# Rotating halves for rotary position embedding: a TensorE product with a permutation in place of a VectorE shuffle

**Profiler page.** One profiled execution on the slowest core, in us unless ns is written; L12 is line 12 of the kernel. 1 busy time (PEld: TensorE's weight loads), 2 busy tenths in 40 slices (PEclk: granted clock), 3 DMA queues, 4 the chain that ended last, 5 costly groups with the idle time before them and its releaser, 6 DMA issues.

```text
span 1634.0 us, 24948 instructions
## 1 busy us (share of the span) xinstructions
PE 1540.4 (94%) x9458; PEld 1033.2 (63%) x9458; DVE 746.6 (46%) x1630; ACT 553.5 (34%) x1255; POOL 35.8 (2%) x108
## 2 busy tenths in 40 slices
PE   6999999989999899998999999998999889998997
PEld 4576876655655555565588876466575356556985
DVE  2123344421522421442467755334456356675676
ACT  0242143322422422353211343223234455555034
POOL 0000000000000000000000000000000011111000
PEclk9999999989999999999999999999999999999999
DMA  9200020220310320320234521221211300000543
GB/s 381 84 26 14 14 91 14 85 94 30 130 67 24 130 78 13 130 78 13 100 119 159 185 87 52 76 61 43 65 52 59 122 20 1 27 10 20 173 156 134
DMA packets 55238, 131.49 MB, mean 80 GB/s; under 512 B 6032, under 2 KB 27792, under 8 KB 53776
## 3 DMA queue, kind: packets, MB, share of 16 engines
q1 hardware_dynamic: 55120, 129.89, 22.6%
HBM read 119.77 MB, written 10.09 MB: 79 GB/s over the span
## 4 chain that ended last, share of the span: by engine, by line
PE 80%; DVE 8%; issue 6%; ACT 4%; DMA 1%; SPq 0%; POOL 0%; DVEq 0%; ACTq 0%; POOLq 0%
PE proj L1221 19%; PE mixed L1221 16%; PE mixed L1171 4%; PE mixed L1205 4%; PE turned L1322 4%; PE turned L1338 4%; PE proj L1205 3%; PE scores L1171 3%; PE scores L1300 2%; PE scores L1303 2%; ACT vstage L2056 2%; ACT work L2056 1%; PE scores L1221 1%; PE scores L1477 1%; PE mixed L1208 1%
## 5 line engine op out<-in xcount | busy, mean ns | idle before, releaser
L1221 PE MATMUL proj<-hT,weights 128*128 128x512 f32 (+1 forms) x848 | 345.3, 553 | 9.8 <-DVE yT L1627 4.0
L1221 PE MATMUL mixed<-hT,weights 128*128 128x512 f32 (+1 forms) x768 | 300.5, 538 | 2.2 <-ACT pair L2056 1.2
L1221 PEld LDWEIGHTS proj<-hT,weights 128*128 128x128 f32 x848 | 155.1, 190 | 150.0 <-issue 142.2
L1221 PEld LDWEIGHTS mixed<-hT,weights 128*128 128x128 f32 x768 | 142.2, 192 | 118.1 <-issue 110.5
L2056 ACT ACTIVATE work<-turned 128x512 f32<-128x512 f32 (+2 forms) x136 | 72.7, 534 | 150.6 <-PE turned L1322 112.5
L2056 ACT ACTIVATE work<-work,stat 128x640 f32<-128x640 f32 (+8 forms) x98 | 74.0, 755 | 22.3 <-DVE stat L1761 20.1
L1790 DVE TENSOR_TENSOR yT<-turned,work 128x128 f32<-128x128 f32 x72 | 21.0, 292 | 128.5 <-PE turned L1338 105.2
L1322 PE MATMUL turned<-consts,work 128*128 128x128 f32 (+3 forms) x448 | 68.7, 282 | 10.1 <-DVE yT L1790 5.8
L1322 PEld LDWEIGHTS turned<-consts,work 128*128 128x128 f32 (+3 forms) x448 | 48.0, 138 | 40.5 <-issue 16.9
L1205 PE MATMUL mixed<-weights,hT 128*128 128x256 f32 x288 | 66.5, 387 | 4.3 <-issue 4.3
L2056 ACT ACTIVATE pair<-mixed 128x512 f32<-128x512 f32 (+1 forms) x29 | 16.0, 553 | 152.0 <-PE mixed L1221 60.9
(11 more groups left out here) (339 smaller groups left out, 2532.4 us busy)
## 6 DMA issues: line engine op xcount, KB each, us to landing
weights<-in_weights SPq DMA_DIRECT2D x130, 512.0 KB, 4.3
tables<-in_bias SPq DMA_DIRECT2D x8, 1281.0 KB, 8.2
pair<-in_weights SPq DMA_DIRECT2D x20, 512.0 KB, 6.7
hT<-in_xT SPq DMA_DIRECT2D x8, 640.0 KB, 15.9
yT<-in_weights SPq DMA_DIRECT2D x8, 512.0 KB, 8.8
work<-in_xT SPq DMA_DIRECT2D x16, 256.0 KB, 2.8
x1T<-yT SPq DMA_DIRECT2D x8, 512.0 KB, 3.5
work<-rows SPq DMA_DIRECT2D x32, 128.0 KB, 3.2
```

Source lines behind the costliest of these rows:

```text
L1221: last = nc.tensor.matmul(PJ[BANK_OF[u]][:, 0:n], weights[:, w % WBUFS, k, :], src[:, k, t0:t0 + n], start=(k == 0), stop=(k == KT - 1))
```

**Timings so far.**

| what | value |
|---|---|
| time, median of three runs | 1636.77 us (1635.82 to 1637.19) |
| profiled execution, own time | 1635.82 us |
| profiled execution, span | 1634.0 us |
| mean granted TensorE clock | 0.991 |
| TensorE matmul busy | 1540.4 us (94%) |
| VectorE busy | 746.6 us (46%) |
| ScalarE busy | 553.5 us (34%) |
| chain that ended last | PE 80%, DVE 8%, issue 6%, ACT 4% |

**Reference program.**

```python
def axial_rope(x, rows, cols):
    half = x.shape[-1] // 2
    nf = half // 2
    freqs = ROPE_BASE ** (-jnp.arange(nf, dtype=F32) / nf)

    def rot(xp, pos):
        ang = pos[:, None] * freqs[None, :]
        cos = jnp.cos(ang).astype(x.dtype)
        sin = jnp.sin(ang).astype(x.dtype)
        x1, x2 = xp[..., :nf], xp[..., nf:]
        return jnp.concatenate([x1 * cos - x2 * sin, x1 * sin + x2 * cos], axis=-1)

    return jnp.concatenate([rot(x[..., :half], rows), rot(x[..., half:], cols)], axis=-1)
...
    qd = axial_rope(heads(pl[5], SW_HEADS), rows, cols)
    kd = axial_rope(heads(pl[6], SW_KV_HEADS), rows, cols)
...
    od = swa_attn(qd, kd, vd, kdc, vdc, sw_sink)
```

**Patch.** The shuffle of partitions becomes a product of the staged chunk with a signed permutation matrix, kept among the constants; VectorE then multiplies the product, read from its PSUM bank, by the sine table, whose sign has moved into the matrix. The rope step takes a bank from the rotation. In `interleave` a rope was attached to the filler step behind it (or to the last one) and did not count; now it counts as a filler step of its own.

```diff
--- before.py
+++ after.py
@@ -69,7 +69,7 @@
 CONST = {}
 _off = 0
 for _name, _w in (("ident", P), ("tri_f", P), ("tri_b", P), ("stri_f", P), ("stri_b", P), ("ones", P),
-                  ("mask", 3 * CHUNK), ("add", 3 * P), ("band", 3 * P + 2 * CTX)):
+                  ("mask", 3 * CHUNK), ("add", 3 * P), ("perm", P), ("band", 3 * P + 2 * CTX)):
     CONST[_name] = (_off, _w)
     _off += _w
 CONST_W = _off
@@ -155,33 +155,21 @@
     out, done, other = [], 0, 0
     marked = any(s[0] == "gap" for s in main)
     slots, passed = (sum(s[0] == "gap" for s in main) if marked else len(main)), 0
-    units, ropes = [], []
-    for s in filler:
-        if s[0] == "rope":
-            ropes.append(s)
-        else:
-            units.append(ropes + [s])
-            ropes = []
-    if ropes:
-        units[-1] += ropes
 
     def under_way():
-        if not 0 < done < len(units):
-            return False
-        s = next(x for x in units[done] if x[0] != "rope")
-        return s[0] == "mm" and s[7] > 0
+        return 0 < done < len(filler) and filler[done][0] == "mm" and filler[done][7] > 0
 
     for s in main:
         if s[0] == "lin_turn" and under_way():
             while other and under_way():
-                out += units[done]
+                out.append(filler[done])
                 done += 1
             other += under_way()
         if s[0] != "gap":
             out.append(s)
         passed += not marked or s[0] == "gap"
-        while done < passed * len(units) // slots:
-            out += units[done]
+        while done < passed * len(filler) // slots:
+            out.append(filler[done])
             done += 1
             other = other if under_way() else 0
     return out
@@ -249,7 +237,7 @@
         bank, stage = Slot(), Slot()
         out += [("mm", kind, dest, t0, n, bank, stage, part) for part in range(4)]
         if dest in ("rq", "kk") and t0 >= CTX:
-            out.append(("rope", kind, dest, t0, n, None, stage))
+            out.append(("rope", kind, dest, t0, n, Slot(), stage))
     if dest == "v":
         out += [("vgather", kind[1], g, Slot()) for g in range(-(-VG // 4))]
     return out
@@ -506,7 +494,7 @@
                 newest.pop(b, None)
                 BANK_TURN.pop(b, None)
             continue
-        at = {"mm": 5, "ada": 3, "ada_turn": 3, "lin_turn": 2, "rows_turn": 2, "vgather": 3, "gates": 3, "gates_sum": 3, "fast": 5}.get(st[0])
+        at = {"mm": 5, "rope": 5, "ada": 3, "ada_turn": 3, "lin_turn": 2, "rows_turn": 2, "vgather": 3, "gates": 3, "gates_sum": 3, "fast": 5}.get(st[0])
         if at is not None and st[at] is not None:
             fresh = st[at] not in banks
             st[at] = banks.setdefault(st[at], len(banks))
@@ -1260,6 +1248,13 @@
                 done(nc.tensor.matmul(PJ[BANK_OF[u]][:, 0:n], tables[:, GATES_SUM_AT:GATES_SUM_AT + P],
                                       vstage[:, stage % 2, 0:n], start=True, stop=True), ("proj", u), ("stage_used", stage))
 
+            def s_rope(kind, dest, t0, n, u, stage):
+
+                pe.wait_ge(*at(("staged", stage)))
+                wait_bank(pe, u)
+                done(nc.tensor.matmul(PJ[BANK_OF[u]][:, 0:n], const("perm"), vstage[:, stage % 2, 0:n], start=True,
+                                      stop=True), ("proj", u))
+
             def s_vgather(j, g, u):
 
                 if g == 0:
@@ -1537,7 +1532,7 @@
                 done(last, ("proj", u))
 
             part = {"setup": s_setup, "ada": s_ada, "ada_turn": s_ada_turn, "early": s_early,
-                    "mm": s_mm, "fast": s_fast, "gates": s_gates, "gates_sum": s_gates_sum, "vgather": s_vgather, "scores": s_scores,
+                    "mm": s_mm, "fast": s_fast, "gates": s_gates, "gates_sum": s_gates_sum, "rope": s_rope, "vgather": s_vgather, "scores": s_scores,
                     "ptrans": s_ptrans, "pv": s_pv, "gate0": s_gate0,
                     "lin_scale": s_lin_scale, "lin_attend": s_lin_attend, "ml_keys": s_ml_keys,
                     "ml_past": s_ml_past, "ml_attend": s_ml_attend, "ml_update": s_ml_update, "ml_inside": s_ml_inside,
@@ -1718,10 +1713,11 @@
 
             def s_rope(kind, dest, t0, n, u, stage):
 
-                dve.wait_ge(*at(("staged", stage)))
+                dve.wait_ge(*at(("proj", u)))
                 if kind == ("sw", 0, "k") and t0 == CTX:
                     dve.wait_ge(*at(("tables",)))
                 st = vstage[:, stage % 2, 0:n]
+                ps = PJ[BANK_OF[u]][:, 0:n]
                 if dest == "kk":
                     dst, key = kvT[:, t0:t0 + n], ("filled", "sw", 0, "kk")
                 else:
@@ -1730,8 +1726,7 @@
                         dve.wait_ge(*at(r))
                     dst, key = pq(slot)[:, t0:t0 + n], ("filled", "sw", kind[1], "rq")
                 lo = t0 - CTX
-                link(V.stream_shuffle(dst, st, [(r + 16) % 32 for r in range(32)]))
-                link(V.tensor_tensor(dst, dst, tables[:, LAT + lo:LAT + lo + n], ALU.mult))
+                link(V.tensor_tensor(dst, ps, tables[:, LAT + lo:LAT + lo + n], ALU.mult), ("proj_free", u))
                 link(V.tensor_tensor(st, st, tables[:, lo:lo + n], ALU.mult))
                 link(V.tensor_tensor(dst, dst, st, ALU.add), ("stage_used", stage), *([key] if t0 + n == T else []))
 
@@ -2345,6 +2340,14 @@
         "band": np.concatenate([np.zeros((P, CTX)), np.where(t >= s, 0.0, NEG), np.zeros((P, P)),
                                 np.where(t <= s, 0.0, NEG), np.zeros((P, CTX))], 1),
     }
+
+    perm = np.zeros((P, P))
+    for r in range(P):
+        if r % 32 < 16:
+            perm[r + 16, r] = -1.0
+        else:
+            perm[r - 16, r] = 1.0
+    parts["perm"] = perm
     out = np.zeros((P, CONST_W), np.float32)
     for name, (o, n) in CONST.items():
         out[:, o:o + n] = parts[name]
@@ -2365,7 +2368,7 @@
         where = (pos // GRID_W if r % DH < DH // 2 else pos % GRID_W).astype(np.float32)
         ang = (where * freqs[r % 16]).astype(np.float32)
         out[r, 0:LAT] = np.cos(ang)
-        out[r, LAT:2 * LAT] = -np.sin(ang) if r % 32 < 16 else np.sin(ang)
+        out[r, LAT:2 * LAT] = np.sin(ang)
     return out
```

**Outcome.** Change in run time: +0.87%.

The changed kernel takes 1651.33 us (median of 4 runs, 1650.0 to 1653.6), the kernel before 1636.98 us beside it: a ratio of 1.0087, 95% interval 1.0069 to 1.0105. It is slower by 14.35 us, 0.9%, where 6.6 us were forecast.

The account below looks back on a forecast made before the run. The prediction took TensorE to bound the stretch where the change acts. Its terms, 8.6 + 3 - 3 - 2 = 6.6 us slower, gave 1643.4 us, between 1638.5 and 1648.5, with slower at 0.80.

Parts of the forecast that it names:

- The products were to cost 8.6 us, all on the path: Second layer's ropes, on TensorE: ten f32 products of 128 by 512 at 0.86 us each add 8.6 us.
- So nothing is added there: Two ropes of the keys: TensorE already waits 0.83 and 0.93 us for the staging copy, so no new waiting.
- Three other ropes were to wait 1 us each for the copy, 3 us in all: Two ropes in the scans, one in the first head pair: product closely follows projection, estimated 1 us new waiting each.
- At the changes of head pair 3 us were to come back: Three changes of head pair: rope ends sooner, scores wait some 1 us less each after TensorE's new wait, 3 us.
- Waits at the transposes were to get filled, 2 us: Gaps with ten steps instead of eight: waits of about 0.3 us for the transposes' bank get filled, some 2 us.

**Why the prediction was wrong in size.**

The forecast was slower by 6.6 us; it came out slower by 14.35 us. The direction was right, and so was the price of the products. What failed is what the new order of steps does at the keys.

**The main cause** of the 14.35 us is twofold. The ten products cost some 8.6 us of TensorE, which bounds this stretch. The new order of steps costs another 6.7 us at the two ropes of the keys, and this is the largest piece that the forecast lacked. With the order undone there, and nowhere else, the changed kernel lost 12.3 us in its trace instead of 19.0 from ahead of the ropes to the end of the attention. The times alone, 10.2 us above the kernel before instead of 14.35, don't separate the two, as their intervals overlap; the traces do. The order alone, on the kernel before and without a product, showed the same waits and the same low clock at the keys. There the two add up: 6.9 us for the order alone and 1.8 us for the products alone, 8.7 us for both. Behind the keys they don't: alone they lost 16.2 and 9.8 us, together 10.3. The order alone had the clock at half for 6.8 us behind each change of head pair, which the two together had not (3.6 to 3.9 us lost for each of the later pairs, against 1.7 to 1.8).

**The products were to cost 8.6 us, all on the path: right.** An f32 product was counted at 0.86 us from the spacing of the projection's records. With only the products added and the old order kept, the two at the keys cost 1.8 us. With each product issued twice, ten more cost about 8.6 us, once 3.05 us of low clock that the changed kernel didn't have are taken off. The shuffle took 0.72 us, less than the product that replaced it, and on an engine that was 46% busy, so the exchange itself was a loss.

**"So nothing is added there", said of the two ropes of the keys, is the step that failed.** The forecast's reason was that TensorE waits there for the copy already. It had waited 0.83 and 0.93 us, and the forecast took these waits as fixed. They are what is left of a race: ScalarE does the staging copy only when it has done its part of the scan (squares for a norm at the first of these ropes, exponentials at the second), which waits for VectorE, while TensorE fills that time with parts of the projection. When ropes count as steps of their own, more steps are dealt into each gap; one part of two products, 1.72 us, moved one gap ahead, so that less stood between the scan's work and the copy. The wait rose to 2.38 and 2.65 us, 3.3 us more. The first of these projections and its copy, first before and then after:

```profile
1157.91 1.88 PE L1221 MATMUL proj<-hT,weights 128*128 128x512 f32 x4
...
1162.00 5.32 PE L1221 MATMUL proj<-hT,weights 128*128 128x512 f32 x12
...
1167.40 0.60 ACT L2056 ACTIVATE vstage<-proj 128x512 f32<-128x512 f32 x1 [0.19 <-PE proj L1221]
...
```

```profile
1154.24 3.60 PE L1209 MATMUL proj<-hT,weights 128*128 128x512 f32 x8
...
1160.04 3.60 PE L1209 MATMUL proj<-hT,weights 128*128 128x512 f32 x8
...
1165.28 0.60 ACT L2051 ACTIVATE vstage<-proj 128x512 f32<-128x512 f32 x1
...
```

Before, the projection ended at 1167.32 us and the copy began at 1167.40 us; after, it ended at 1163.64 us, and the copy began at 1165.28 us, right behind ScalarE's part of the scan.

**No clock in the sum.** Behind both of these waits the granted clock was at 1.2 instead of 2.4 GHz for 3.4 us, 1.7 us lost each time, 3.4 us in all. The Trainium skill's page "TensorE: Matmul & The Clock Gate" (section "What's actually happening") says that the clock has these two levels and that how busy the array was sets them; the traces agree on the two levels, and those of the keys fit what it says of the cause, with 0.86 granted over 25 us around the long waits, and 1.00 where the waits were put back to 0.83 and 0.93 us. With the 3.3 us of waits this makes the 6.7 us.

**Three other ropes were to wait 1 us each for the copy, 3 us in all: right in sum, but another wait was left out.** Two waits of the first pair's queries in the scans were 0.77 and 1.60 us, that of the second pair's first chunk 1.70 us, 4.1 us in place of one of 0.83 us before, so 3.2 us more. A further wait was not thought of: the projection of the first pair's second chunk waited 1.75 us for a bank that VectorE had still to read. This is the new order again, and not the banks that the products take: with the order alone, where a rope takes no bank, the wait at this place was 3.06 us. With the old order and the products there was none at this place, but their banks made another one ahead of it, 2.29 us.

**At the changes of head pair 3 us were to come back: 0.8 us did.** Before, the scores waited 3.25, 2.53 and 2.53 us for the rope's last addition. In the changed kernel the product waits 1.45 us for the copy, and the scores 1.06 us for the additions: 2.51 us together. The forecast saw both waits, but set the new one of TensorE too low. The last part of the projection stands one gap earlier, but ScalarE has two exponentials in that gap, so the copy ended just before the product started, at 1349.94 us, 1.45 us after TensorE was ready.

**Waits at the transposes were to get filled, 2 us: smaller.** Up to the end of the attention the waits of the transposes that take most of them (line 1322 of the kernel before) for ScalarE fell from 5.2 us in 15 waits to 4.6 us in 13, and one of 0.3 us at another line went: about 1 us.

Summed by what the trace shows: 8.6 us of products, 6.7 us at the keys, 5.0 us of waits in the first pair's stretch (0.77 + 1.75 + 1.60 + 1.70 - 0.83), less 0.8 us at the changes of pair and about 1 us filled, is 18.5 us of the 19.0 us between the marks. That the span grew by 14.2 us only is due to stretches that the change does not touch: the profile of the kernel before had fallen 3.8 us behind ahead of the ropes, in part by 3.4 us of half clock at 289 us, and lost 1.7 us to another one at 1572 us. What sets those was not tried. So the cost of the change itself may lie above the measured 14.35 us, whose interval reaches from 11.3 to 17.2 us.

**What stays open:** how the low clock comes about. A wait of 3.25 us at a change of pair was followed by full clock in the kernel before, and one of 3.26 us by 6.8 us of half clock when only the order was changed. A wait of 2.39 or 2.40 us for VectorE, the same one in seven kernels, was followed by 3.4 us at half clock in two of them (from 1289.5 us where the products read the cosine table without waiting for the copy, from 1295.7 us where each product stood twice) and by full clock in five, the kernel before and the changed one among them. So the length of a wait alone does not tell.

**What to carry to other kernels.**

A wait that a profile shows is not a constant: ask what fills the time ahead of it, and whether the change moves any of that filler away. When a change adds a step to a list that is dealt out evenly, every other step moves too; measure the new order alone, without the new work, before the price of the work is discussed. Moving work from an engine at 46% to one at 94% needs a wait in exactly that place to be filled, and each product needs a bank, whose former reader becomes one more thing to wait for.

**What the runs showed of the hardware that was not expected.**

Waits of 2.3 to 2.7 us on TensorE were followed by 3.4 us at half clock in four kernels (the changed one, the one whose products read the cosine table in place of the copy, the one with the new order alone, the one with each product twice), at both of the keys' ropes; waits of 0.83 and 0.93 us at the same two places never were, in three kernels. In the kernel with the order alone the clock stayed at half for 6.8 us behind each of the three changes of head pair, 0.66 granted over 10 us; in the five kernels with products in the same gap it stayed at 1.00, and so it did in the kernel before, with waits of 3.25 and 2.53 us there and no product. In the new order, two waits of 1.45 and 1.06 us with a product between them (1.7 to 1.8 us lost for a pair) were cheaper than one of 3.26 us with the low clock behind it (3.6 to 3.9 us).
